# Products that walk their columns backwards, and weight parts interleaved element by element

**Trace summary.** One profiled execution on the slowest core, in us unless ns is written; L12 is line 12 of the kernel. 1 busy time (PEld: TensorE's weight loads), 2 busy tenths in 40 slices (PEclk: granted clock), 3 DMA queues, 4 the chain that ended last, 5 costly groups with the idle time before them and its releaser, 6 DMA issues.

```text
span 1479.4 us, 20930 instructions
## 1 busy us (share of the span) xinstructions
PE 1456.1 (98%) x8774; PEld 1448.6 (98%) x8774; DVE 781.2 (53%) x744; ACT 308.7 (21%) x329; POOL 26.4 (2%) x57
## 2 busy tenths in 40 slices
PE   6999999999999999999999999999999999999997
PEld 6999999999999999999999999999999999999997
DVE  5575888755642225346635363545454535354545
ACT  5321111111252214134111111111111111101012
POOL 3000000000000000000000000000000000000001
PEclk9999999999999999999999999999999999999999
DMA  5111111111022222112202020201010101010103
GB/s 188 53 43 43 43 43 43 41 45 43 29 72 71 71 71 64 43 43 72 72 15 71 14 71 14 71 26 59 28 57 28 57 28 57 28 57 29 61 2 121
DMA packets 107898, 77.18 MB, mean 52 GB/s; under 512 B 2469, under 2 KB 101527, under 8 KB 107863
## 3 DMA queue, kind: packets, MB, share of 16 engines
q1 hardware_dynamic: 106631, 72.22, 15.6%
q10 hardware_dynamic: 1232, 4.46, 0.9%
HBM read 72.04 MB, written 4.63 MB: 52 GB/s over the span
## 4 chain that ended last, share of the span: by engine, by line
PE 98%; DVE 1%; DMA 0%; POOL 0%; ACT 0%; issue 0%; DVEq 0%; SPq 0%
PE X L400 48%; PE Y L400 47%; PE S L562 1%; DMA xr<-in_x_prompt 0%; PE S L510 0%; PE Y L455 0%; DVE out_rows L1336 0%; PE S L668 0%; PE S L528 0%; PE Y L668 0%; POOL stats L377 0%; PE S L455 0%; DVE h_lo L957 0%; ACT h_hi L717 0%; DVE res L1345 0%
## 5 line engine op out<-in xcount | busy, mean ns | idle before, releaser
L400 PE MATMUL X<-h_hi,w_hi 128*128 128x364 f32 (+1 forms) x1056 | 347.7, 329 | 2.6 <-issue 2.4
L400 PE MATMUL X<-h_lo,w_hi 128*128 128x364 f32 (+1 forms) x1056 | 348.3, 330 | 0.0
L400 PE MATMUL Y<-h_lo,w_hi 128*128 128x364 f32 (+3 forms) x1056 | 347.6, 329 | 0.0
L400 PE MATMUL Y<-h_hi,w_hi 128*128 128x364 f32 (+3 forms) x1056 | 347.3, 329 | 0.0
L400 PE MATMUL X<-h_hi,w_lo 128*128 128x364 f32 (+1 forms) x1056 | 346.9, 329 | 0.0
L400 PE MATMUL Y<-h_hi,w_lo 128*128 128x364 f32 (+3 forms) x1056 | 346.3, 328 | 0.0
L957 DVE TENSOR_TENSOR w_lo<-w_raw,w_hi 128x1024 fp32r<-128x1024 f32 (+1 forms) x104 | 118.7, 1142 | 415.5 <-ACT w_hi L704 415.5
L704 ACT ACTIVATE w_hi<-w_raw 128x1024 fp32r<-128x1024 f32 (+1 forms) x104 | 103.2, 993 | 798.7 <-PE Y L400 485.9
L400 PEld LDWEIGHTS X<-h_hi,w_hi 128*128 128x128 f32 x1056 | 199.1, 189 | 3.4 <-issue 2.8
L400 PEld LDWEIGHTS Y<-h_hi,w_hi 128*128 128x128 f32 x1056 | 198.5, 188 | 0.6 <-issue 0.5
L400 PEld LDWEIGHTS X<-h_hi,w_lo 128*128 128x128 f32 x1056 | 199.0, 188 | 0.0
(11 more groups left out here) (166 smaller groups left out, 1380.4 us busy)
## 6 DMA issues: line engine op xcount, KB each, us to landing
w_raw<-in_w_up SPq DMA_DIRECT2D x44, 512.0 KB, 3.7
w_raw<-in_w_in SPq DMA_DIRECT2D x36, 512.0 KB, 3.7
mid<-in_w_down SPq DMA_DIRECT2D x11, 1024.0 KB, 5.9
xr<-in_x_prompt SPq DMA_DIRECT2D x8, 512.0 KB, 3.8
xr<-in_x_prompt ACTq DMA_DIRECT2D x8, 512.0 KB, 4.3
w_raw<-in_w_o SPq DMA_DIRECT2D x8, 512.0 KB, 3.4
out_y_prompt<-out_rows SPq DMA_DIRECT2D x8, 512.0 KB
w_raw<-in_w_b_out SPq DMA_DIRECT2D x8, 256.0 KB, 2.6
```

The source lines that it names most:

```text
L400: done = pe.matmul(dst, w, act[:, k, cols[0]:cols[1]], start=(first and p == 0), stop=(last and p == 2))
```

**Timings so far.**

| | before |
|---|---|
| time, median of 3 | 1480.91 us (1480.51 to 1480.96) |
| span of the profiled execution | 1479.4 us |
| TensorE matmul busy | 1456.1 us (98%), 8774 instructions |
| TensorE weight load busy | 1448.6 us (98%) |
| VectorE busy | 781.2 us (53%) |
| ScalarE busy | 308.7 us (21%) |
| DMA | 77.18 MB, mean 52 GB/s |
| chain that ended last | TensorE 98%, VectorE 1% |

**Reference program.**

```python
h = rms_norm(x, norm1_g)
z = h @ w_in                                   # 1024 -> 4608
u = a_val * sigmoid(a_gate); u = causal_dwconv(u, 31 taps)
y_a = silu(layer_norm(u + b_dw_a)) @ w_a_out   # 512 -> 1024
y_b = (b_g * causal_dwconv(c_g * b_val, 3 taps)) @ w_b_out
x = x + (sigmoid(gA) * y_a + sigmoid(gB) * y_b) @ w_o
h = rms_norm(x, norm2_g)
f_gate, f_val = split(h @ w_up)                # 1024 -> 2 * 2816
x = x + (silu(causal_dwconv(f_gate, 3 taps)) * f_val) @ w_down
y = rms_norm(x, final_g)
```

**Change tried.** Both parts of a weight block now lie in one tensor, element for element: hi at even, lo at odd places. `w_hi` and `w_lo` become views of it with a step of two elements (8 bytes), and the splits and the weight loads use these views. In `products` the columns of the moving operand and those of the PSUM destination are both reversed, so the same sums land in the same places, from the last column to the first.

```diff
-    w_hi, _ = place("w_hi", [P, 2, KD * P], F32R)
-    w_lo, _ = place("w_lo", [P, 2, KD * P], F32R)
+    w_parts, _ = place("w_parts", [P, 2, KD * P, 2], F32R)
+    w_hi, w_lo = w_parts[:, :, :, 0], w_parts[:, :, :, 1]
...
-    wd_hi, _ = place("wd_hi", [P, 2, D], F32R, mid_at + 4 * 2 * D)
-    wd_lo, _ = place("wd_lo", [P, 2, D], F32R, mid_at + 4 * 4 * D)
+    wd_parts, _ = place("wd_parts", [P, 2, D, 2], F32R, mid_at + 4 * 2 * D)
+    wd_hi, wd_lo = wd_parts[:, :, :, 0], wd_parts[:, :, :, 1]
...
                 for p, (w, act) in enumerate(((w_at[0], hi), (w_at[0], lo), (w_at[1], hi))):
-                    done = pe.matmul(dst, w, act[:, k, cols[0]:cols[1]], start=(first and p == 0), stop=(last and p == 2))
+                    done = pe.matmul(dst[:, ::-1], w, act[:, k, cols[0]:cols[1]][:, ::-1], start=(first and p == 0),
+                                     stop=(last and p == 2))
```

**Forecast.** The prediction took TensorE to bound the kernel, with one product every 166.3 ns. It expected unchanged spacing and splits that fit off the path, so no change: 1481 us, range 1474 to 1640 us.

**Outcome.** The kernel needs nearly the same time, 0.43% more.

The changed kernel takes 1487.44 us (1487.21 to 1487.68, 4 runs) against 1480.93 us (1480.51 to 1481.51, 4 runs) of the kernel before: ratio 1.0043, 95% interval 1.003 to 1.0055. It is slower by 6.5 us, 0.43%. The profiled execution spans 1485.5 us, 6.1 us more than the one of before.

A forecast was written before the change was run, and what follows sets the result against it.

The forecast's parts named there:

- only the spacing of products can move the end: TensorE, busy for all 300.00 us from 900 to 1200 us: only the time between products, 166.3 ns, can change the total.
- The price: On TensorE, one nanosecond more per product was put at 8.8 us over 8,774 instructions.
- the splits are off the path: ScalarE and VectorE splits, 993 and 1142 ns, serve a block needed a unit later; even doubled, 2.1 us more would fit.
- no reason for the spacing to change: TensorE products stay 166.3 ns apart: reversed elements remain neighbours and weights have gaps of one element; expected change none.
- the weight load has room: Weight load beside a product: 128-column products with a load each are 130 ns apart, leaving some 36 ns of room.
- half the rate: Strongest slower case: reverse walk streams at half rate, about 166 ns on each of 8,774 instructions, 1,457 us, ending near 2,938 us.

**Why the prediction was half right.**

The forecast was no change, 1481 us, in a range of 1474 to 1640 us, with a chance of 0.52 for the same and 0.38 for slower. The kernel takes 1487.44 us against 1480.93 us, ratio 1.0043 (1.003 to 1.0055): in the range and within 0.5% of the forecast, but slower clear of the noise, where the sum had no change at all. That the time came so near is in part luck: nothing in the prediction gave a size to a small loss of spacing, and this one is 2.5 ns in under a quarter of the products.

**The main cause.** The products of the first chunk of the 8-block units come further apart. (A unit makes 128 output channels from 8 or 4 weight blocks; its rows come in three chunks, the first of 362 columns, 2 to 363, the others of 364.) In the changed kernel 2,038 distances between such products grew from 165.92 to 168.43 ns, 5.1 us of the 6.1 us by which the profiled spans differ, while those of the 364-column products stayed at 167.40 ns on the mean. Either part of the change does it: with the weights interleaved and the products forward these distances are 167.6 ns and the kernel takes 1485.13 us; with the products reversed and the weights in two tensors they are 168.2 ns and the profiled run takes 1485.56 us. Reading backwards is enough; writing PSUM backwards beside it adds nothing (5033 products started from 600 to 1440 us without it, 5034 with it, 5048 before). Of the 2.5 ns, 1.4 hang on where the backward walk lies: with the full change and columns 361 down to 0, still 362 of them, the distances are 167.0 ns and the kernel takes 1484.21 us; with columns 363 down to 0 it takes 1482.98 us, although each of these products has two columns more. The other part does not go away: with all 364 columns the kernel takes 1480.32 us without the change, and 1484.58, 1483.10 and 1482.98 us with the interleaving, the reversal and both.

Why the chip paces products so was not measured, and the cause below the spacing stays open. Columns of 4 bytes and rows of 1,092 put column 2 half way into 16 bytes and column 0 at their start, and the other two chunks begin and end at such borders. That this alignment is the reason is not shown, and two readings speak against it as the only one. In the kernel before, the same forward first chunk took 164.8 ns per product behind another 8-block unit and 167.3 ns behind the down projection, so what ran before counts as well; after the change both are near 168 ns (167.9 and 167.7). And in the down projection the 362-column products, which end at column 2 too, came only 0.3 ns further apart, while its aligned second and third chunks moved by +1.1 and -1.4 ns. What the change mostly took away is the short pace of 164.8 ns.

**Right: only the spacing of products can move the end.** TensorE was busy for all 300 us from 900 to 1200 us in both kernels, at the full granted clock, with 1804 starts before and 1798 after, and its longest wait went from 8.9 to 9.1 us. The price held too: one nanosecond on each of 8,774 instructions was put at 8.8 us, and by it 2.5 ns on 2,038 of them are 5.1 us; with the 1.5 us of a clock drop and less the 0.5 us of an early lead that is the 6.1 us between the profiled spans.

**Right: the splits are off the path.** ScalarE's split went from 993 to 1097 ns, VectorE's from 1142 to 1144 ns, within the 2.1 us that were allowed, and no new wait of TensorE came of it.

**Wrong: no reason for the spacing to change.** This step failed. The prediction held that reversed elements are still neighbours and that a gap of one element between weights does no harm, so that the spacing stays; it took one spacing of 166.3 ns for all products and did not ask by chunk. Measured, the first-chunk distances grew by 2.5 ns. The Trainium skill (SBUF — State Buffer, Door 1: The DMA port swizzle, its remark on cachelines of 16 bytes) says that at least two accesses in one line give the full rate, and that each access that crosses to a new line pays a penalty, for which it has no size. Read by its first half, both a reversed walk of 4-byte elements and weights at a step of 8 bytes would be free. The runs differ from that by a little: 1485.13 us for the weights alone and 1485.56 us for the profiled run of the reversal alone, against 1480.83 us.

**Half right: the weight load has room.** The prediction gave a load some 36 ns of room behind a product, since 128-column products with a load each are 130 ns apart. The load's mean duration grew from 188 to 196 ns, well within that. Yet with the interleaving alone the kernel took 1485.13 us, 4.3 us more, and with the interleaving and 364 columns in the first chunk 1484.58 us, 4.3 us more than at this width without it. From 600 to 1440 us the interleaved kernel starts 5035 products, 13 fewer than before; the reversal alone loses 14 and both together 19. So room by duration did not make the load's step free, and the two parts share a loss rather than adding theirs: either one alone already takes the first chunks behind another 8-block unit from 164.8 to 167.1 or 167.6 ns, and both together to 167.9 ns. Why is open.

**Not met: half the rate.** A reversed walk at half rate would have ended near 2,938 us. Reading alone reversed, with PSUM written forward, started 5033 products from 600 to 1440 us, and with both reversed 5034. The Trainium skill (PSUM — Partial Sum Buffer, Specifications (TRN2)) says that a non-contiguous access pattern slows matmuls significantly; a reversed run of neighbours, as these two counts show, does not count as one here.

**Not foreseen: a clock drop.** In the profiled execution of the changed kernel the granted clock fell to 1.2 GHz near 411.8 us, after 18 products of one column and some full ones, and 11 products came 302 ns apart: about 1.5 us. The profile of before has the same products and no drop. The profile with only the reading reversed has it too (a clock of 0.66 from 411 to 416 us); those with both sides reversed and the weights in two tensors, and with the full change at 364 columns, do not. The three other runs of the changed kernel have no trace, but a mean granted clock of 0.999 against 0.998 in the profiled one, which speaks against such a drop in them (an estimate: 3.4 us at 1.2 instead of 2.4 GHz lower the mean by 0.001); they still took 1487.21 to 1487.64 us, against 1487.68 us. So the 1.5 us belong to the profiled run, and are not shown to be part of the 6.5 us between the medians.

**What to carry to other kernels.**

When back-to-back products fill TensorE, 1 ns of spacing is the whole question (8,774 instructions, 8.8 us), and equal column counts do not mean equal spacing: compare start to start, by chunk, by first and last column, and by what ran just before. The kernel before already had two paces for the same products, 164.8 and 167.3 ns; a short pace like that is what a harmless-looking change can lose. Before changing the order of an access, look at the chunk whose borders differ from the others; here two pad columns read along cost nothing forward (ratio to the kernel before 0.9994) and gave time back backward (1.0043 to 1.0015). Don't add up the costs of two layout changes that were measured one by one: 13 and 14 products lost in 840 us were 19 together.

**What the runs showed that was not expected.**

- Products with two columns more came closer together: those of 362 columns, backwards down to column 2, are 168.43 ns apart, those of 364 columns 167.40 ns in the same trace.
- The units from 600 to 666 us have fixed lengths: 11.95 us before, 12.03 us with both parts, 12.00 us with the interleaving and 12.01 us with the reversal; at 364 columns 11.97 us with neither part and 11.99 us in the three others. Before, the units right behind the down projection take 12.01 us as well: the same first chunk takes 167.3 ns per product there, and 164.8 ns behind another 8-block unit.
- ScalarE's copy of 1,024 columns took 1097 ns on the mean when it wrote at a step of two elements and 993 ns when it wrote neighbours; VectorE's subtraction, which reads and writes at that step, stayed the same (1142 and 1144 ns).
